# Moving the finishing of the gate tile ahead of the copies of the transposed weights in VectorE's queue, in a two-layer hybrid block

**Profiler page.** How to read it: one execution, slowest core, us unless ns; L and a number is a source line. 1 busy time by engine, 2 the same in 40 slices (tenths; PEclk the granted TensorE clock), 3 DMA queues, 4 the chain that set the end, 5 groups by cost and what they waited for, 6 DMA issues and landing times. The chain is left out here.

```text
span 2433.6 us, 42726 instructions
## 1 busy us (share of the span) xinstructions
PE 2189.4 (90%) x17996; PEld 1712.6 (70%) x17996; DVE 1545.6 (64%) x2007; ACT 865.1 (36%) x1371; POOL 784.5 (32%) x468
## 2 busy tenths in 40 slices
PE   7779999838899999799999968978999999999898
PEld 2657777637899967587777746856777777777666
DVE  5878657776677345688888883055274655735654
ACT  3343443312332264533333322144343433423321
POOL 0324443300001233677777742432332111111111
PEclk9889999958999999899999988998999999999899
DMA  6553233466656441122222225252221111111512
GB/s 270 198 172 132 94 126 130 139 191 168 164 122 159 93 156 61 54 90 81 79 78 78 78 97 209 95 184 99 78 95 71 35 53 61 36 52 44 191 70 78
DMA packets 250750, 271.45 MB, mean 112 GB/s; under 512 B 156984, under 2 KB 188344, under 8 KB 246208
## 3 DMA queue, kind: packets, MB, share of 16 engines
q1 hardware_dynamic: 245952, 251.94, 32.2%
q10 hardware_dynamic: 4608, 16.78, 1.9%
HBM read 200.48 MB, written 68.19 MB: 110 GB/s over the span
## 5 line engine op out<-in xcount | busy, mean ns | idle before, releaser
L105 PE MATMUL b_ps<-h_hi,b_wpool 128*128 128x512 f32 (+1 forms) x976 | 304.7, 390 | 18.6 <-DVE h_lo L918 7.0
L2799 PE MATMUL g_ps<-g_h_hi,w 128*128 128x512 f32 x784 | 258.4, 401 | 4.9 <-ACT g_q L2992 4.9
L3112 POOL TENSOR_TENSOR w<-raw_down,w 128x1024 fp32r<-128x1024 f32 x38 | 93.9, 2472 | 459.8 <-ACT w L2970 459.8
L105 PEld LDWEIGHTS b_ps<-h_hi,b_wpool 128*128 128x128 f32 x976 | 185.2, 195 | 67.8 <-issue 19.4
L2133 DVE SCALAR_TENSOR_TENSOR e_vars<-e_grid,vec,e_vars 128x1024 f32<-128x1024 f32 x176 | 226.2, 1285 | 3.9
L105 PE MATMUL b_ps<-h_lo,b_wpool 128*128 128x512 f32 (+1 forms) x488 | 186.4, 382 | 0.0
L2799 PEld LDWEIGHTS g_ps<-g_h_hi,w 128*128 128x128 f32 x784 | 147.1, 188 | 40.2 <-ACT g_q L2992 5.6
L2799 PE MATMUL g_ps<-g_h_lo,w 128*128 128x512 f32 x392 | 154.8, 395 | 0.0
L2348 PE MATMUL g_pb<-g_z_hi,g_down_hi 128*128 128x512 f32 x286 | 118.1, 413 | 36.1 <-DVE g_z_lo L2502 29.5
L2494 POOL TENSOR_TENSOR g_down_lo<-raw_down,g_down_hi 128x1408 fp32r<-128x1408 f32 x26 | 85.3, 3282 | 183.2 <-ACT g_down_hi L2404 183.2
L714 POOL TENSOR_TENSOR b_wpool<-raw_in,b_wpool 128x1024 fp32r<-128x1024 f32 x26 | 65.9, 2534 | 173.2 <-ACT b_wpool L512 173.2
(11 more groups left out here) (491 smaller groups left out, 5842.6 us busy)
## 6 DMA issues: line engine op xcount, KB each, us to landing
e_raw_up<-w_ffn SPq DMA_DIRECT2D x22, 1024.0 KB, 4.8
raw_down<-w_down SPq DMA_DIRECT2D x32, 704.0 KB, 4.1
c_op<-ops SPq DMA_DIRECT2D x40, 512.0 KB, 4.5
raw_down<-w SPq DMA_DIRECT2D x38, 512.0 KB, 3.5
b_xin<-ada_rows ACTq DMA_DIRECT2D x32, 512.0 KB, 4.9
ops<-b_xin SPq DMA_DIRECT2D x16, 1024.0 KB, 4.1
raw_in<-w SPq DMA_DIRECT2D x26, 512.0 KB, 4.0
zs<-e_z SPq DMA_DIRECT2D x22, 512.0 KB, 2.6
```

The source lines that it names most:

```text
L105: last = nc.tensor.matmul(out, w[:, k, :], x[:, k, cols], start=(k == 0 and n == 0), stop=(k == nk - 1 and n == 2))
L2799: mm = nc.tensor.matmul(out_bank, ww[w % 2][:, k], xx[g][:, k], start=(k == 0 and a == 0), stop=(k == KD - 1 and a == 2))
L3112: nc.gpsimd.tensor_tensor(w_lo[w % 2], raw[:, w % 2], w_hi[w % 2].bitcast(F32), ALU.subtract).then_inc(sem("lo"), 1)
```

**Timings so far.**

| what | us |
| --- | --- |
| median of 3 executions | 2425.23 |
| lowest and highest | 2423.21, 2435.49 |
| the profiled execution, its own time | 2435.49 |
| span of its profile | 2433.6 |
| busy in it: TensorE matmuls | 2189.4 (90%) |
| busy in it: VectorE | 1545.6 (64%) |
| busy in it: ScalarE | 865.1 (36%) |
| busy in it: GpSimd | 784.5 (32%) |

**Task.**

```python
def hybrid_layer(x, norm_g, w_in, b_f, q_norm_g, k_norm_g, w_pool, pool_scale, w_out):
    h = rms_norm_2(x, norm_g)
    proj = jnp.einsum('bsd,de->bse', h, w_in)
    idx = np.cumsum(IN_SPLITS)[:-1].tolist()
    (fq, fk, fv, fg, ff, px, pg, sq, sk, sv, sg) = jnp.split(proj, idx, axis=-1)
    fq = rms_norm_2(to_heads_2(fq, FOX_HEADS), q_norm_g)
    fk = rms_norm_2(to_heads_2(fk, FOX_HEADS), k_norm_g)
    fv = to_heads_2(fv, FOX_HEADS)
    log_f = jax.nn.log_sigmoid((ff + b_f).astype(jnp.float32)).transpose(0, 2, 1)
    fox_out = from_heads(forgetting_attention(fq, fk, fv, log_f)) * jax.nn.silu(fg)
    pool_out = multiscale_pool(px, w_pool, pool_scale) * jax.nn.silu(pg)
    sb = stick_breaking_attention(to_heads_2(sq, SB_HEADS), to_heads_2(sk, SB_HEADS), to_heads_2(sv, SB_HEADS))
    sb_out = from_heads(sb) * jax.nn.silu(sg)
    mixed = jnp.concatenate([fox_out, pool_out, sb_out], axis=-1)
    return x + jnp.einsum('bse,ed->bsd', mixed, w_out)
```

**Change tried.** In the loop over the 48 blocks, VectorE's queue holds the SiLU of the gate's tile ahead of the copies of both heads' transposed weights, and no longer behind them and behind the reciprocal of the denominators. It stays behind `gated(i - 1)`. Nothing else moves, and no instruction is added or taken away. It concerns blocks 6 and 7 of the turns 0 to 4, ten instructions in all.

```diff
@@ -3326,14 +3326,14 @@
                     add_part(slot_at(p))
                 if i:
                     gated(i - 1)
+                if n < LAST:
+                    project_gate(n + 1, p)
                 unturned(i, 0)
                 if slots:
                     add_part(slot_at(p) + 1)
                 unturned(i, 1)
                 if n < FOX:
                     inverse(i)
-                if n < LAST:
-                    project_gate(n + 1, p)
                 if slots > 2:
                     add_part(slot_at(p) + 2)
             add_part(PARTS - 3)
```

**Forecast.** The prediction took TensorE's almost unbroken chain of waits in the attention stage as the bound. Ten moved SiLUs add 5 x 0.65 + 5 x 0.57 = about 6 us, giving 2431 us, between 2424 and 2437.

**After the run.** Slower: a run takes 0.84% more time than it did.

The changed kernel takes 2449.89 us (median of 15 executions, 2435.56 to 2455.21), the kernel before 2429.41 us beside it (median of 15, 2423.21 to 2437.07). The ratio is 1.0084, with a 95% interval of 1.0072 to 1.0097: slower by 20.5 us, where 6 us were forecast. The instructions are the same and the lines quoted keep their numbers, so rows of both kernels compare directly.

A forecast was written before the change was run, and what follows sets the result against it.

The forecast's parts named there:

- Taking the SiLU away from its old place frees nothing: Old place in VectorE's queue: VectorE already sat idle 0.53 us behind the SiLU awaiting TensorE's scores, so no gain.
- VectorE never waits for ScalarE at the new place: New place: ScalarE has written the copy of g by 2019.61, before VectorE's first copy of transposed weights at 2020.78.
- TensorE waits for exactly the copy that the SiLU delays: Head 1's transposes: TensorE already idles 0.18 us until this copy ends, and the SiLU delays it by 0.67 us.
- Block 6 costs 0.65 us in each turn: Block 6, five turns: the delayed copy makes the block about 0.65 us longer, 5 x 0.65 in the sum.
- Block 7 costs 0.55 us in turns 0 to 3 and 0.67 in turn 4: Block 7: transposes just behind v's hide a little delay, 0.55 us; turn 4's 1.11 us wait grows by the whole instruction.
- The strongest way to slower: each late copy costs TensorE twice, 13 us in all: Head 1's transposes, then scores or values: 10 x 1.3 = 13 us, making 2438 us; chance of slower by over 0.5%: 0.08.

**Why the prediction was wrong.**

**The main cause.** The change put VectorE's SiLU of block 7 where GpSimd subtracts a weight tile, and there the SiLU takes 2.5 to 2.6 us instead of 0.67 in each of five turns. TensorE waits for the copy of transposed weights that stands behind the SiLU in VectorE's queue: over the attention stage its waits for this copy grew from 6.2 to 20.9 us. With both SiLUs moved and GpSimd's subtraction held until the SiLU was done, the SiLU took 0.68 us again and the kernel's ratio to the one before fell from 1.0084 to 1.0024. With only block 7's SiLU moved the ratio was 1.0056; with only block 6's it was 1.0008.

**Where the loss is, in one profile of each kernel.** In block 6, TensorE's wait grows by 0.58 us in turns 0 to 2, by 0.23 in turn 3, where it was 0.53 already, and by 0.60 in turn 4: 2.6 us. In block 7 it grows by 2.5 us in four turns and by 2.1 in turn 2, where it was 0.42 already: 12.2 us. The lower granted clock costs 3.6 us in the first blocks of turns 1 to 4, and 1.0 us in the end of block 7 (54.33 us for the four blocks 7 of turns 0 to 3, against 53.32 with TensorE's wait filled by useless work). The sum is 19.3 us. Not all of the last wait stays: from block 7 of turn 4 to the end of the program the profile has 165.1 us instead of 164.1, so of the 2.5 us of that block only 1 us is left there, and a kernel in which that block was not touched took 165.2 us for the same stretch. So about 17.8 us are placed, against 20.5 us between the medians, whose interval reaches from 17.5 to 23.6 us.

The spans of the two profiles differ by only 11.6 us (2445.2 and 2433.6), since in this pair of executions the changed kernel was 7.6 us ahead when the loop's first projection began (1865.95 against 1873.53). From there to the end it takes 19.2 us more (579.25 and 560.07). 1.6 of them lie in the very first block, ahead of every moved SiLU: it ran at a mean clock of 0.79 instead of 1.00. The same block was slow (0.86) in two of the four kernels of the experiments and not in the other two, so this part is not put down to the change.

**Step by step.**

- *Taking the SiLU away from its old place frees nothing.* Right. VectorE's idle time behind the old place only grew, from 0.53 to 1.11 us.
- *VectorE never waits for ScalarE at the new place.* Right. ScalarE's write of g ended at 2018.07 and the SiLU began at 2019.22.
- *TensorE waits for exactly the copy that the SiLU delays.* Right, and the loss that the trace places is this wait and the lower clock behind it: over the attention stage the wait grew from 6.2 to 20.9 us.
- *Block 6 costs 0.65 us in each turn.* Right within a tenth in four turns (0.58 to 0.60). In turn 3 it was 0.23: there TensorE waited 0.53 us for the copy already, VectorE sat idle for 0.28 us ahead of the copy, and part of the SiLU went into that idle time.
- *Block 7 costs 0.55 us in turns 0 to 3 and 0.67 in turn 4.* This is the step that failed. The instruction's 0.67 us was measured at the old place and carried to the new one, though the duration depends on what GpSimd does meanwhile. The mechanism (the copy comes late by the SiLU's length) was right, the term was mis-sized: it measured 12.2 us in sum instead of 5 x 0.57. With GpSimd held back, TensorE's wait in block 7 of turn 1 was 0.65 us, close to the 0.55 forecast. With 12.2 us in the sum the forecast is 2425.2 + 3.3 + 12.2 = 2441 us, already over the upper end of 2437.
- *The strongest way to slower: each late copy costs TensorE twice, 13 us in all.* No second wait showed: TensorE's other waits were the same before and after within 0.3 us. The loss was larger and its reason another.
- *The starting point.* The forecast of 2431 us was built on 2425.2 us for the kernel before, which took 2429.4 us beside the changed one. So 4.2 us of the distance between 2431 and 2449.9 are not the change's, and 14.5 are.
- *Nothing was said of TensorE's clock.* After the 2.5 us waits the mean granted clock was 0.87 to 0.92 in three of four blocks; 1.00 is the 2.4 GHz level throughout, and a mean below it has time at the 1.2 GHz level in it. With TensorE kept at work for 2.35 us of the wait, the clock stayed at 1.00 in all four. Behind waits of 0.65 us the projections kept their 5.65 us too. That the idle time lowers the clock rests on these few blocks, one profile of each kernel; the times do not separate it. The Trainium skill, in "TensorE: Matmul & The Clock Gate", section "What's actually happening", says that the default state is throttled and activity releases the throttle. These runs agree as far as they go: the clock stayed at 1.00 where TensorE was kept at work.

**It could have been seen beforehand.** Two pieces of evidence stood in the trace of the kernel before. The first is the place where the SiLU would go, block 7 of turn 1, in the timeline of all engines:

```profile
2032.58 2.36 POOL L3112 TENSOR_TENSOR w<-raw_down,w 128x1024 fp32r<-128x1024 f32 x1 [21.52 <-ACT w L2970]
2032.72 0.29 DVE L3292 TENSOR_TENSOR x<-g_ps,raw_down 128x128 f32<-128x128 f32 x1
2032.94 1.29 DVE L3260 COPY g_pt<-g_pb 128x512 f32<-128x512 f32 x2
```

GpSimd works from 2032.58 to 2034.94, and the copy begins at 2032.94, which is where the SiLU would begin. The copy takes 1.29 us beside GpSimd as it does without it, so the neighbour looks harmless. But the copy reads only PSUM, and the product in the row above it reads one tile from PSUM and one from SBUF. The SiLU reads two tiles from SBUF. The second piece is the same SiLU instruction ahead of the loop, where it happened to meet GpSimd:

```profile
1872.35 2.45 POOL L3112 TENSOR_TENSOR w<-raw_down,w 128x1024 fp32r<-128x1024 f32 x1 [7.81 <-ACT w L2970]
1872.48 2.87 DVE L3192 SCALAR_TENSOR_TENSOR g_gs<-g_gs,g_sq 128x512 f32<-128x512 f32 x1
```

It took 2.87 us. GpSimd ended at 1874.80 and the SiLU at 1875.35, again 0.55 us later. The summary of the line had warned as well, with a median of 676 ns and a maximum of 2887; that maximum is one more such case, at 1797.92 beside GpSimd, and it too ended 0.55 us behind GpSimd. Inside the loop another instruction of the same kind gave the same sign: VectorE's square of a 128x512 tile in SBUF, which is both of its inputs, took 0.69 us elsewhere and 2.37 us at 1963.04 and at 2045.90, where GpSimd was at work. So the SiLU does not seem to run at a lower rate beside GpSimd; it looks held up until GpSimd ends. The Trainium skill states in "SBUF — State Buffer", section "Who interferes with whom", that a VectorE instruction with two SBUF inputs contends with a GpSimd instruction that reads SBUF, and that one with at most one SBUF input, outside the 2-port modes, does not. In the section "Summary: rules for kernel authors" of the same page, "SBUF — State Buffer", the Trainium skill adds that the second one to issue is blocked until the first finishes. The rows agree: the SiLU with two SBUF inputs began after GpSimd and ended 0.55 us behind GpSimd's end, while the product with one and the copy with none kept their 0.29 and 1.29 us. By this rule and the 0.55 us of the row, block 7's SiLU would have ended at 2035.5, behind GpSimd's 2034.94, with the copy 1.9 us later than the plain forecast had it.

**What to carry to other kernels.**

A duration belongs to a place: before an instruction is moved to where another engine will wait for it, look at what GpSimd does there, count the instruction's SBUF inputs, and look at the slowest case of its line, not only at its median. An in-order queue passes such a delay on to whatever stands behind it, here a 0.6 us copy that TensorE needed. If the move is wanted, let GpSimd's work with slack wait for it: that alone took back seven tenths of the loss here (1.0084 to 1.0024). And a wait of 2.5 us of TensorE can cost more than itself, since the work behind it may run at a lower clock: 4.6 us in all here, against 12.2 us of the waits themselves.

**What the runs showed of the hardware that was not expected.**

- The two-input SiLU instruction of VectorE (128x512, fp32) took 2.5 to 2.9 us instead of 0.67 when it began beside a GpSimd subtraction of 128x1024, and ended 0.54 to 0.56 us behind it in every such row of the two kernels. The hold-up works in the other direction too: in turn 4 GpSimd's subtraction began at 2287.94 within a VectorE product of two SBUF tiles that ended at 2289.02, and took 3.28 us instead of 2.35.
- Waits of 2.5 us lowered the clock in only some of the turns: three of four in the changed kernel's profile, two of four with block 7 alone moved. Ahead of the very first block of the loop TensorE waits 2.23 us in all six kernels, the one before included, and the mean clock of that block was 1.00 in three of the profiles and 0.79, 0.86 and 0.86 in the others. Which waits are hit is not explained here.
- 20 useless transposes inside such a wait (2.35 us of the 2.5) kept the clock at 1.00 in the four blocks behind it. The useless work ended before the copy that TensorE waits for, and head 1's transposes began 3.31 us behind the SiLU's start, as in the changed kernel (3.30). How much of a whole run's time it gives back is less sure, as the two intervals of the ratio touch.
